# Attention steps through all heads of the first query tile, then all of the second, in an eight-core hybrid block

## The chip, the cores and the metric

The kernel runs as one program on the 8 cores of one Trainium2 chip. Each core computes two tiles of 128 rows of the output, and every core needs all 2048 keys and values, which it computes itself. The metric is the device time of the slowest core in microseconds (us).

## What is computed

The reference is one residual block. A normalised input is projected once; one branch is a gated causal convolution, the other is differential attention; both are projected, merged by gates, projected again, normalised and added to the input. The change lies in the attention and behind it:

```python
sc = einsum('bqhmd,bshmd->bhmqs', qi, k) * scale          # 4 heads, 2 maps each, 64 channels a map
sc = where(allowed, sc + bias, -inf)                      # bias by distance, mask by chunks of 64
p = softmax(sc, axis=-1)
p = p[:, :, 0] - lam * p[:, :, 1]                         # the difference of the two maps
o = einsum('bhqs,bshv->bqhv', p, v)                       # 128 value channels a head
o = rmsnorm(o, sub_g) * (1.0 - lambda_init)
y_a = (o.reshape(B, S, D_ATTN) * silu(z_a)) @ w_attn_proj
out = (gates[:, :, 0] * y_c + gates[:, :, 1] * y_a) @ w_out
x = x + rmsnorm(out, norm_post_g)
```

Core c owns query tiles c and c + 8. The first can see at most 1024 keys (2 blocks of 512), the second up to 2048 (4 blocks).

## The kernel before

Up to about 298 us a core projects its own rows and computes keys and values. Then come eight attention steps, one for each pair of own tile and head (`STEP_ORDER`, L87). `step_tile(s)` and `step_head(s)` read it, `key_blocks(s)` (L102) gives 2 blocks for the first tile (a **short** step) and 4 for the second (a **long** step), and `pieces(s)` (L110) cuts the scores into pieces (b, m): 1024 keys b of map m. A short step has 2 pieces, a long one 4. Everything else that depends on a step (which keys, the length of softmax, transposes and products with values, the order of PSUM banks in `place_jobs`) is derived from these. In the order before, the steps 0 to 7 are short, short, long, long, short, short, long, long.

A step s is a chain over the engines:

- PE `score` (L1928): 4 matmuls of 128x512 a piece, into PSUM banks 0 and 1 (map 0) or 2 and 3 (map 1). A second piece of the same map can only start when the first has been drained.
- DVE `add_distance` (L1323, instruction at L1333): adds the bias, writes the scores to SBUF, keeps the row maximum, drains the bank. DVE `negate_max` (L1339, instruction L1342).
- ACT `exps` (L995, instruction L1000): exponential of each map in place, with row sums.
- DVE `invert_sum` (L1347), `set_coefficient` (L1352), `subtract_maps` (L1355, instruction L1363): probs = map 0 + coefficient * map 1, one instruction for each 1024 keys.
- PE `turn_probs` (L1945, instruction L1803): transposes, a group of 4 for each 512 keys, into banks 4 and 5 alternately; ACT `copy_probs` (L1003, instruction L1010) copies each group out and so frees the bank.
- PE `times_values` (L1950, instruction L1960), then ACT `measure_out` (L1013, L1017), three small POOL instructions (`make_out_rstd`, L1132 to L1138), and DVE `gate_out` (L1367, L1371).

Each engine runs its own list in a fixed order, and nothing overtakes on an engine. The lists are staggered. In step s, PE does the scores of s, the transposes of s-2 and the values of s-2 (loop at L2007): first `FRONT[s]` pieces, then two groups of transposes (`TURNED`), then the other pieces, the other groups and the values. DVE does the adds of s, then `invert_sum(s-1)`, `negate_max(s)`, `set_coefficient(s-1)`, `gate_out(s-3)`, `subtract_maps(s-1)`. ACT (loop at L1042) does `exps(s-1)` for map 0 and map 1, `measure_out(s-3)`, `copy_probs(s-2)`; for a step in `COPIES_BETWEEN` (L117) the exponential of map 1 comes behind `copy_probs(s-2)`.

The last step is written out (L1655 on): DVE adds its first two pieces, does `invert_sum(6)`, `set_coefficient(6)`, `subtract_maps(6)`, `gate_out(4)`, adds the other two, then `gate_out(5)` and `negate_max(7)`; then `copy_attention(0)` and `split_attention(0)` make the operands of the first attention projection (`attention_out`, L1975), with splits of late weights among what follows.

Twelve late weight chunks (n = 0 to 11, 512 KB each; 0 to 3 are the attention projection, 4 to 11 the output projection) are loaded by SP (`load_late`, L669), split into a high part on ACT (L1038) and a low part on DVE (L1156, `late_lo`). Chunks 2 to 9 lie in the key strips, two to a head, and may be loaded once that head's last scores are done. `LATE_IN_STEP` says after which step ACT splits which chunk, `LATE_BY_STEP` which chunk DVE splits within a step. SP also spreads the queries of each step: `spread_query(s)` (L682), 8 small DMAs into one of two slots, which must wait for the last scores of step s-2; PE's first score of a step waits for it.

Of the kernel before, what the change touches and what calls it, by code (L numbers as in the profile page):

```python
# [15 lines left out]
N_HEADS = 4  # L16
# [13 lines left out]
OWN = 2  # L30
# [4 lines left out]
STEPS = OWN * N_HEADS  # L35
# [48 lines left out]
    return 2.0 ** (-8.0 * (head + 1) / N_HEADS)  # L84

STEP_ORDER = ((0, 0), (0, 1), (1, 0), (1, 1), (0, 2), (0, 3), (1, 2), (1, 3))  # L87

def step_tile(s):  # L90
    return STEP_ORDER[s][0]

def step_head(s):
    return STEP_ORDER[s][1]

# [5 lines left out]
def key_blocks(s):  # L102

    return (step_tile(s) + 1) * SEQ // OWN // BANK
# [5 lines left out]
def pieces(s):  # L110
    return [(b, m) for b in range(key_blocks(s) // PAIR) for m in range(MAPS)]

FRONT = {2: 2, 3: 2, 4: 2, 5: 1, 6: 2, 7: 2}
TURNED = 2

COPIES_BETWEEN = (4, 5)  # L117
SEAM = TILES - 2

# [36 lines left out]
def last_jobs():  # L157
# [3 lines left out]
    for s in range(2, STEPS):  # L161
        mine = scores_of(s)
        turns = [("p_t", s - 2, g) for g in range(key_blocks(s - 2))]
        jobs += mine[:FRONT[s]] + turns[:TURNED] + mine[FRONT[s]:] + turns[TURNED:]
        jobs.append(("pv", s - 2))
# [60 lines left out]
    return len([m for m in range(n + 1) if ring_slot(m) == ring_slot(n)])  # L226

LATE_BY_STEP = {4: 1, 5: 2}
LATE_IN_STEP = {2: (1,), 3: (2, 3), 4: (4,), 5: (5,), 7: (6, 7), 8: (8, 9), 9: (10, 11)}  # L230
DISTANCE_STEPS = 4 * SEQ // BANK

# [21 lines left out]
def program(nc, ctx, dram):  # L255
# [206 lines left out]
    def bank(job):  # L462
        b = PLACE[job][0]
        if job[0] == "s":
            return banks[:, b:b + PAIR, :].rearrange("p b c -> p (b c)")
        return banks[:, b, :]

    def wait_filled(engine, job):

        b, count = PLACE[job]  # L470
        engine.wait_ge(filled[b], count)
# [54 lines left out]
    def _(sp):  # L526
# [142 lines left out]
        def load_late(n):  # L669
            if n < 2:  # L670

                wait_filled(sp, ("v", 12 + n))
            elif n < 10:

                head = (n - 2) // 2
                wait_filled(sp, scores_of(max(s for s in range(STEPS) if step_head(s) == head))[-1])
            else:

                sp.wait_ge(probs_ready, map_parts(STEPS - 2))
            sp.dma_start(late_raw[n][:, :], dram["w_late"][n, :, :]).then_inc(late_loaded[n], 16)  # L680

        def spread_query(s):  # L682

            if s >= 2:

                wait_filled(sp, ("s", s - 2, *pieces(s - 2)[-1]))
            i, h = step_tile(s), step_head(s)
            for part, q in enumerate((q_hi, q_lo)):
                for m in range(MAPS):
                    rows = q[m * HEAD_DIM:(m + 1) * HEAD_DIM, h, i * P:(i + 1) * P].bitcast(F32)  # L690
                    for r in range(2):
                        sp.dma_start(q_parts[r * HEAD_DIM:(r + 1) * HEAD_DIM, s % 2, m, part, :].bitcast(F32), rows)\
                            .then_inc(q_spread[s % 2], 16)
# [3 lines left out]
        spread_query(1)  # L697
        load_late(0)
        load_late(1)
        spread_query(2)  # L700
        spread_query(3)
        load_late(2)
        load_late(3)
        spread_query(4)
        load_late(4)
        load_late(5)
        for s in range(5, STEPS):
            spread_query(s)
        for s in range(STEPS - 2, STEPS):
            sp.wait_ge(q_spread[s % 2], spread_turn(s))  # L710
        sp.dma_start(post_g[:, :], dram["norm_post"].to_broadcast((P, D_MODEL))).then_inc(post_g_loaded, 16)
# [30 lines left out]
    def _(act):  # L742
# [252 lines left out]
        def exps(s, maps=range(MAPS)):  # L995
            n = key_blocks(s) * BANK
            act.wait_ge(max_ready, s + 1)
            for m in maps:
                row = scores[:, s % 2, m, 0:n]
                nc.scalar.activation(row, row, ACT.Exp, bias=neg_max[:, s % 2, m:m + 1], scale=slope(step_head(s)),  # L1000
                                     accum_out=row_sum[:, s, m:m + 1]).then_inc(exp_ready, 1)

        def copy_probs(s):  # L1003
            if s >= 2:

                wait_filled(act, ("pv", s - 2))
            for g in range(key_blocks(s)):
                job = ("p_t", s, g)
                wait_filled(act, job)
                nc.scalar.copy(probs_t[s][:, 4 * g:4 * (g + 1), :].rearrange("p k c -> p (k c)"), bank(job))\  # L1010
                    .then_inc(drains(job), 1)

        def measure_out(s):  # L1013

            job = ("pv", s)
            wait_filled(act, job)
            nc.scalar.activation(bank(job)[:, P:2 * P], bank(job)[:, 0:P], ACT.Square,  # L1017
                                 accum_out=o_ssq[:, s:s + 1]).then_inc(o_ssq_ready, 1)
# [17 lines left out]
        def split_late(n):  # L1036
            act.wait_ge(late_loaded[n], 16)
            nc.scalar.copy(late_hi[n][:, :], late_raw[n][:, :]).then_inc(late_hi_ready, 1)  # L1038
# [3 lines left out]
        for s in range(2, STEPS):  # L1042
            exps(s - 1, (0,))
            if s not in COPIES_BETWEEN:
                exps(s - 1, (1,))
            if s >= 3:
                measure_out(s - 3)
            copy_probs(s - 2)
            if s in COPIES_BETWEEN:
                exps(s - 1, (1,))  # L1050
            for n in LATE_IN_STEP.get(s, ()):
                split_late(n)
# [3 lines left out]
        measure_out(STEPS - 2)  # L1056
        for n in LATE_IN_STEP[STEPS]:
            split_late(n)
        copy_probs(STEPS - 1)
        for n in LATE_IN_STEP[STEPS + 1]:  # L1060
            split_late(n)
# [92 lines left out]
    def _(dve):  # L1154
        def subtract_high(out, raw, high, signal):
            nc.vector.tensor_tensor(out, raw, high.bitcast(F32), ALU.subtract).then_inc(signal, 1)  # L1156
# [166 lines left out]
        def add_distance(s, b, m):  # L1323

            job = ("s", s, b, m)
            if b > 0:
                wait_drained(dve, ("s", s, b - 1, m))
            elif s >= 2:

                dve.wait_ge(probs_ready, map_parts(s - 2))  # L1330
            wait_filled(dve, job)
            first = (SEQ // OWN) * (OWN - 1 - step_tile(s)) + b * PAIR * BANK
            nc.vector.tensor_tensor_reduce(out=scores[:, s % 2, m, b * PAIR * BANK:(b + 1) * PAIR * BANK],  # L1333
                                           in0=bank(job), in1=distance[:, first:first + PAIR * BANK], scale=1.0,
                                           scalar=row_max[:, s % 2, b - 1, m:m + 1] if b > 0 else -3e38,
                                           op0=ALU.add, op1=ALU.max,
                                           accum_out=row_max[:, s % 2, b, m:m + 1]).then_inc(drains(job), 1)

        def negate_max(s):  # L1339
            for m in range(MAPS):  # L1340
                wait_drained(dve, ("s", s, key_blocks(s) // PAIR - 1, m))
            nc.vector.tensor_scalar(neg_max[:, s % 2, :], row_max[:, s % 2, key_blocks(s) // PAIR - 1, :],  # L1342
                                    -slope(step_head(s)), None, ALU.mult).then_inc(max_ready, 1)

        def invert_sum(s):
            dve.wait_ge(exp_ready, MAPS * (s + 1))
            nc.vector.reciprocal(coef[:, s, 0:1], row_sum[:, s, 1:2]).then_inc(coef_step, 1)  # L1347
# [27 lines left out]
        def copy_attention(i):  # L1375
            wait_filled(dve, ("o_t", i))
            nc.vector.tensor_copy(attn_hi[:, i, :, :].rearrange("p c n -> p (c n)"), bank(("o_t", i)))\
                .then_inc(attn_hi_ready, 1)
# [6 lines left out]
        def split_late(n):  # L1385
            dve.wait_ge(late_hi_ready, n + 1)
            subtract_high(late_lo[n][:, :], late_raw[n][:, :], late_hi[n][:, :], late_lo_ready)
# [253 lines left out]
        for s in range(2, STEPS - 1):  # L1641
            for piece in pieces(s):
                add_distance(s, *piece)
            if s in LATE_BY_STEP:
                split_late(LATE_BY_STEP[s])
            invert_sum(s - 1)
            negate_max(s)
            set_coefficient(s - 1)
            if s >= 3:
                gate_out(s - 3)  # L1650
            subtract_maps(s - 1)
            if s == 5:
                split_late(3)

        last = STEPS - 1  # L1655
        for piece in pieces(last)[:FRONT[last]]:
            add_distance(last, *piece)
# [3 lines left out]
        gate_out(last - 3)  # L1661
        for piece in pieces(last)[FRONT[last]:]:
            add_distance(last, *piece)
        gate_out(last - 2)
        negate_max(last)

        copy_attention(0)
        split_attention(0)
        split_late(4)
# [31 lines left out]
    def _(pe):  # L1701
# [305 lines left out]
        for s in range(2, STEPS):  # L2007
            mine = pieces(s)
            for piece in mine[:FRONT[s]]:
                score(s, *piece)  # L2010
            turn_probs(s - 2, end=TURNED)
            for piece in mine[FRONT[s]:]:
                score(s, *piece)
# [85 lines left out]
```

## Time and profile before

| | us |
|---|---|
| median of 3 runs (409.82 to 410.27) | 410.1 |
| the profiled execution, its own time | 411.52 |
| its span, slowest core (core 2) | 409.7 |
| spans of the 8 cores | 405.6 to 409.7 |
| busy PE / DVE / ACT / POOL | 397.5 / 280.4 / 197.1 / 57.8 |

The granted TensorE clock was 0.997 to 0.999 on the cores. All rows below are of core 2. A row of the timeline is: start in us, length in us, engine, line, operation, tile written and read, count, and in brackets the idle time of the engine before it with what ended it. A length of merged matmuls includes the modelled end of the last one, so the start of the next group tells how long a group took.

### The profile page before, as it was taken

What the parts mean: (1) busy time and instruction counts of PE and PEld (TensorE: products, weight loads), DVE (VectorE), ACT (ScalarE), POOL (GpSimd) and SP (SyncE); (2) the same over time, 40 slices, a digit from 0 to 9 for tenths busy, and PEclk for the clock granted to TensorE, in tenths of its full rate; (3) what the DMA queues carried; (4) which work ended last, traced back from release to release, by engine and by line L of the source; (5) the groups of instructions that cost most, each with busy time, mean ns of one, the idle gap of its engine ahead of it and who ended that gap; (6) DMA issues with size and microseconds to landing.
All of it is one profiled execution on the core that took longest, in us unless ns stands there. A gap on an engine that the chain in (4) does not pass through costs nothing.

```text
span 409.7 us, 5517 instructions; the slowest of 8 cores (405.6 to 409.7 us)
## 1 busy us (share of the span) xinstructions
PE 397.5 (97%) x2075; PEld 338.7 (83%) x2075; DVE 280.4 (68%) x466; ACT 197.1 (48%) x298; POOL 57.8 (14%) x93
## 2 busy tenths in 40 slices
PE   7999999999999999999999999999999999999994
PEld 7989988888887888888888888888888878798783
DVE  1866999999979879636423163258548999989342
ACT  3756978718465363256044251122124786865120
POOL 0002204362013000300021020100000121323000
PEclk9999999999999999999999999999999999999999
DMA  7999764835786576100384411120120531665011
GB/s 182 311 342 329 259 222 160 269 124 174 223 304 237 205 260 229 52 2 0 92 297 176 129 53 51 53 61 16 53 77 26 187 97 49 234 188 204 22 53 52
DMA packets 23987, 61.98 MB, mean 151 GB/s; under 512 B 3084, under 2 KB 8472, under 8 KB 23832
## 3 DMA queue, kind: packets, MB, share of 16 engines
q1 hardware_dynamic: 22808, 60.32, 44.3%
q10 hardware_dynamic: 1152, 1.30, 1.4%
q8 instruction: 17, 0.28, 0.3%
q14 instruction: 10, 0.08, 0.1%
HBM read 55.31 MB, written 4.20 MB: 145 GB/s over the span
## 4 chain that ended last, share of the span: by engine, by line
PE 65%; DVE 15%; ACT 7%; DMA 6%; issue 4%; SPq 1%; POOL 0%; DVEq 0%; POOLq 0%; ACTq 0%
PE banks L1721 42%; PE banks L1833 16%; DMA b_raw<-w_early 4%; PE banks L1803 3%; ACT scores L1000 3%; PE banks L1940 2%; DVE w_lo L1156 2%; DVE kv_lo L1190 2%; PE banks L1960 2%; DMA w_raw<-w_early 2%; DVE conv_out L1237 2%; SPq L531 1%; DVE late_lo L1156 1%; DVE scores L1333 1%; ACT probs_t L1010 1%
## 5 line engine op out<-in xcount | busy, mean ns | idle before, releaser
L1721 PE MATMUL banks<-kv_hi,x_parts 128*128 128x512 f32 x320 | 98.7, 389 | 0.0
L1721 PEld LDWEIGHTS banks<-kv_hi,x_parts 128*128 128x128 f32 x320 | 59.9, 188 | 12.3
L1721 PE MATMUL banks<-kv_lo,x_parts 128*128 128x512 f32 x160 | 62.3, 389 | 0.0
L1833 PE MATMUL banks<-x_parts,kv_hi 128*128 128x512 f32 x192 | 59.5, 391 | 0.0
L1156 DVE TENSOR_TENSOR w_lo<-w_raw,w_hi 128x1024 fp32r<-128x1024 f32 x36 | 43.2, 1218 | 9.2 <-ACT w_hi L767 6.9
L1237 DVE SCALAR_TENSOR_TENSOR conv_out<-conv_in,small_all,conv_out 128x256 f32<-128x256 f32 x120 | 49.0, 476 | 0.0
L767 ACT CAST w_hi<-w_raw 128x1024 fp32r<-128x1024 f32 x32 | 33.0, 1046 | 19.1 <-DMA w_raw<-w_early 19.0
L1833 PEld LDWEIGHTS banks<-x_parts,kv_hi 128*128 128x128 f32 x192 | 35.7, 188 | 7.5
L1833 PE MATMUL banks<-x_parts,kv_lo 128*128 128x512 f32 x96 | 37.4, 389 | 0.0
L1721 PEld LDWEIGHTS banks<-kv_lo,x_parts 128*128 128x128 f32 x160 | 30.0, 188 | 6.3
L1000 ACT ACTIVATE scores<-scores,neg_max 128x1024 f32<-128x1024 f32 (+1 forms) x16 | 25.2, 1577 | 16.6 <-DVE neg_max L1342 16.6
L1156 DVE TENSOR_TENSOR x_parts<-x_raw,x_parts 128x1024 fp32r<-128x1024 f32 x16 | 19.3, 1222 | 19.1 <-ACT x_parts L782 19.1
L1721 PE MATMUL banks<-w_hi,own_hi 128*128 128x512 f32 x80 | 31.7, 396 | 0.6 <-DVE w_lo L1156 0.6
L840 ACT CAST keys<-k_rows 64x512 fp32r<-64x512 f32 x24 | 14.9, 619 | 35.2 <-DVE k_rows L1299 34.9
L1721 PE MATMUL banks<-w_hi,own_lo 128*128 128x512 f32 x80 | 31.5, 394 | 0.0
L1721 PE MATMUL banks<-w_lo,own_hi 128*128 128x512 f32 x80 | 31.5, 394 | 0.0
L1249 DVE TENSOR_SCALAR values<-banks,value_scale 128x512 f32<-128x512 f32 x16 | 12.0, 749 | 27.1 <-PE banks L1721 18.8
L782 ACT CAST x_parts<-x_raw 128x1024 fp32r<-128x1024 f32 x16 | 16.8, 1048 | 24.3 <-DMA x_raw<-x_cols 24.1
L1940 PE MATMUL banks<-keys,q_parts 128*128 128x512 f32 x96 | 25.9, 406 | 0.3 <-DVE row_max L1333 0.3
L1308 DVE TENSOR_TENSOR keys<-k_rows,keys 64x512 fp32r<-64x512 f32 x24 | 16.5, 686 | 12.5 <-ACT keys L840 12.2
L1096 POOL TENSOR_SCALAR mean_sq<-ssq 128x1 f32<-128x1 f32 x16 | 10.1, 633 | 101.4 <-ACT rows_late L787 58.6
L1960 PE MATMUL banks<-values,probs_t 128*128 128x128 f32 x192 | 23.1, 275 | 0.0
(181 smaller groups left out, 759.8 us busy)
## 6 DMA issues: line engine op xcount, KB each, us to landing
w_raw<-w_early SPq DMA_DIRECT2D x32, 512.0 KB, 6.3
x_raw<-x_cols SPq DMA_DIRECT2D x16, 512.0 KB, 4.1
late_raw<-w_late SPq DMA_DIRECT2D x12, 512.0 KB, 4.2
kv_raw<-w_early SPq DMA_DIRECT2D x8, 512.0 KB, 13.7
rows_early<-x_rows SPq DMA_DIRECT2D x8, 512.0 KB, 5.9
rows_late<-x_rows SPq DMA_DIRECT2D x8, 512.0 KB, 5.1
w_raw<-w_early SPq DMA_DIRECT2D x8, 256.0 KB, 9.3
b_raw<-w_early SPq DMA_DIRECT2D x4, 512.0 KB, 16.3
```

The costliest lines, as they stand in the source:

```text
L767: nc.scalar.copy(w_hi[slot][:, :], w_raw[slot][:, :]).then_inc(w_hi_ready, 1)
L782: nc.scalar.copy(x_high(t), x_raw[SLOT[t]][:, :, :]).then_inc(x_hi_ready, 1)
L840: nc.scalar.copy(keys[rows, h, m, group_columns(g)], k_rows[rows, n % 2, :]).then_inc(kt_hi_ready, 1)
L1000: nc.scalar.activation(row, row, ACT.Exp, bias=neg_max[:, s % 2, m:m + 1], scale=slope(step_head(s)), accum_out=row_sum[:, s, m:m + 1]).th ...
L1156: nc.vector.tensor_tensor(out, raw, high.bitcast(F32), ALU.subtract).then_inc(signal, 1)
L1237: nc.vector.scalar_tensor_tensor(out=dst, in0=src, scalar=taps[:, c, tap:tap + 1], in1=dst, op0=ALU.mult, op1=ALU.add).then_inc(conv_step, 1)
L1308: done = nc.vector.tensor_tensor(keys[low, h, m, group_columns(g)], k_rows[high, n % 2, :], keys[high, h, m, group_columns(g)].bitcast(F32 ...
L1721: done = nc.tensor.matmul(out, a, w, start=first and part == 0, stop=last and part == 2)
L1803: done = nc.tensor.transpose(out[:, j * width:(j + 1) * width], source, ident[:, :])
L1833: done = nc.tensor.matmul(out.rearrange("p (a b n) -> p a b n", a=2, b=2), w[:, k, cols], x, start=k == 0 and part == 0, stop=k == KD - 1 ...
L1940: done = nc.tensor.matmul(out[:, half * BANK:(half + 1) * BANK], q_parts[:, s % 2, m, part, :], keys[:, step_head(s), m, block * BANK:(blo ...
L1960: done = nc.tensor.matmul(out[:, 0:P], probs_t[s][:, k, :], values[:, k, step_head(s) * P:(step_head(s) + 1) * P], start=k == 0, stop=k == ...
```

## The change

The steps now go through the four heads of the first tile and then through the four of the second, so steps 0 to 3 are short and 4 to 7 long. `FRONT[5]` becomes 2, since step 5 is long now. `COPIES_BETWEEN` names the steps 6 and 7 where it named 4 and 5. A head's last scores now fall in step 4, 5, 6 or 7 (before: 2, 3, 6, 7), so SP issues chunks 2 and 3 behind the queries of step 6 and chunks 4 and 5 behind those of step 7; ACT splits chunks 2, 3, 4 and 5 in steps 5, 6, 6 and 7; DVE splits chunk 1 in step 3, chunk 2 in step 6, and chunk 3 between `negate_max(7)` and `copy_attention(0)`.

```diff
-STEP_ORDER = ((0, 0), (0, 1), (1, 0), (1, 1), (0, 2), (0, 3), (1, 2), (1, 3))
+STEP_ORDER = tuple((i, h) for i in range(OWN) for h in range(N_HEADS))
...
-FRONT = {2: 2, 3: 2, 4: 2, 5: 1, 6: 2, 7: 2}
+FRONT = {2: 2, 3: 2, 4: 2, 5: 2, 6: 2, 7: 2}
...
-COPIES_BETWEEN = (4, 5)
+COPIES_BETWEEN = (6, 7)
...
-LATE_BY_STEP = {4: 1, 5: 2}
-LATE_IN_STEP = {2: (1,), 3: (2, 3), 4: (4,), 5: (5,), 7: (6, 7), 8: (8, 9), 9: (10, 11)}
+LATE_BY_STEP = {3: 1, 6: 2}
+LATE_IN_STEP = {2: (1,), 5: (2,), 6: (3, 4), 7: (5, 6, 7), 8: (8, 9), 9: (10, 11)}
...
         load_late(1)
-        spread_query(2)
-        spread_query(3)
+        for s in range(2, STEPS - 1):
+            spread_query(s)
         load_late(2)
         load_late(3)
-        spread_query(4)
+        spread_query(STEPS - 1)
         load_late(4)
         load_late(5)
-        for s in range(5, STEPS):
-            spread_query(s)
...
             subtract_maps(s - 1)
-            if s == 5:
-                split_late(3)
...
         negate_max(last)
 
+        split_late(3)
         copy_attention(0)
         split_attention(0)
         split_late(4)
```

## Rows read from the trace of the kernel before

**Rows 1.** Windows: bounds, length, busy us (instructions) by engine, clock, DMA share, GB/s

```profile
313.16:334.46 21.30, 20.76 (x137) 17.60 (x136) 19.19 (x35) 16.28 (x24) 2.32 (x6) 1.00 0.40 132
334.46:356.08 21.62, 21.00 (x139) 17.74 (x138) 21.03 (x36) 16.36 (x30) 5.41 (x9) 1.00 0.32 98
356.08:375.00 18.92, 17.91 (x135) 16.38 (x134) 17.28 (x27) 14.05 (x23) 3.94 (x7) 1.00 0.64 216
```

**Rows 2.** Timeline of DVE, steps 2 to 7: adds, subtractions, a split, waits

```profile
314.37 1.22 DVE L1333 CUSTOM_DVE_ANT_0 scores<-banks,distance 128x1024 f32<-128x1024 f32 x1 [0.26 <-PE banks L1940]
...
324.02 1.28 DVE L1333 CUSTOM_DVE_ANT_0 scores<-banks,distance,row_max 128x1024 f32<-128x1024 f32 x1 [0.26 <-PE banks L1940]
...
327.14 2.47 DVE L1363 SCALAR_TENSOR_TENSOR probs<-scores,coef 128x1024 f32<-128x1024 f32 x2
...
331.94 1.22 DVE L1156 TENSOR_TENSOR late_lo<-late_raw,late_hi 128x1024 fp32r<-128x1024 f32 x1
333.78 0.16 DVE L1347 RECIPROCAL coef<-row_sum 128x1 f32<-128x1 f32 x1 [0.62 <-ACT scores L1000]
...
353.33 0.16 DVE L1347 RECIPROCAL coef<-row_sum 128x1 f32<-128x1 f32 x1
...
356.77 0.35 DVE L1371 SCALAR_TENSOR_TENSOR attn_gate<-banks,o_rstd,attn_gate 128x128 f32<-128x128 f32 x1 [0.45 <-POOL o_rstd L1138]
...
359.71 0.15 DVE L1342 TENSOR_SCALAR neg_max<-row_max 128x2 f32<-128x2 f32 x1
```

**Rows 3.** Timeline of PE: scores, transposes, values

```profile
322.67 2.34 PE L1940 MATMUL banks<-keys,q_parts 128*128 128x512 f32 x8 [0.15 <-DVE row_max L1333]
324.87 2.02 PE L1960 MATMUL banks<-values,probs_t 128*128 128x128 f32 x16
...
330.02 1.12 PE L1803 MATMUL banks<-ident,probs 128*128 128x128 f32 x8 [0.39 <-ACT probs_t L1010]
330.97 3.74 PE L1960 MATMUL banks<-values,probs_t 128*128 128x128 f32 x32
334.46 1.17 PE L1940 MATMUL banks<-keys,q_parts 128*128 128x512 f32 x4
```

**Rows 4.** Timeline of ACT: one exponential, two copies, two splits

```profile
327.00 2.02 ACT L1000 ACTIVATE scores<-scores,neg_max 128x2048 f32<-128x2048 f32 x1
...
329.29 1.07 ACT L1010 COPY probs_t<-banks 128x512 f32<-128x512 f32 x2
...
354.43 1.99 ACT L1038 CAST late_hi<-late_raw 128x1024 fp32r<-128x1024 f32 x2
```

**Rows 5.** Timeline of POOL: the quickest and the slowest `make_out_rstd`

```profile
324.47 0.34 POOL L1132 TENSOR_SCALAR o_eps<-row_sum,lam 128x1 f32<-128x1 f32 x1 [61.94 <-ACT banks L1017]
...
325.26 0.55 POOL L1138 TENSOR_TENSOR o_rstd<-o_var,minus_half 128x1 f32<-128x1 f32 x1
...
353.68 0.34 POOL L1132 TENSOR_SCALAR o_eps<-row_sum,lam 128x1 f32<-128x1 f32 x1 [7.97 <-ACT banks L1017]
...
355.34 1.40 POOL L1138 TENSOR_TENSOR o_rstd<-o_var,minus_half 128x1 f32<-128x1 f32 x1
```

**Rows 6.** Timeline of SP's queue: issues of one `spread_query`

```profile
318.89 2.40 SPq L692 DMA_DIRECT2D q_parts<-q_hi  x4
321.33 2.98 SPq L692 DMA_DIRECT2D q_parts<-q_lo  x4
```

**Rows 7.** Issue to landing of the queries' DMAs, by tile `q_parts`

```profile
DMA to landing us min/median/max: 1.7/1.9/3.9
```

**Rows 8.** Issue to landing of the late weights, by tile `late_raw`

```profile
DMA to landing us min/median/max: 3.1/4.2/7.0
```

**Rows 9.** Timeline of DVE behind `negate_max(7)`: splits of chunks 4 and 5

```profile
362.22 2.35 DVE L1156 TENSOR_TENSOR late_lo<-late_raw,late_hi 128x1024 fp32r<-128x1024 f32 x2
```

**Rows 10.** Timeline of PE behind it: first projection matmul, one wait

```profile
362.39 0.48 PE L1721 MATMUL banks<-late_hi,attn_hi 128*128 128x512 f32 x1
...
372.70 0.66 PE L1803 MATMUL banks<-ident,mixed 128*128 128x128 f32 x4 [0.62 <-DVE mixed L1397]
```

## The prediction

> **What bounds the kernel now.** I read the windows first. In 313.16 to 356.08 us, the loop over steps 2 to 7, PE looks full, but so does DVE: 19.2 of 21.3 us and 21.0 of 21.6 [rows 1]. Then I read the timelines of both side by side, asking of each bracket which wait ends last. DVE starts the first add of step 2 at 314.37 and `negate_max(7)` at 359.71 [rows 2]; in these 45.3 us its waits are three of 0.25 to 0.33 us for a score piece (one is shown, at 324.02), 0.62 for an exponential, two small issue gaps of 0.3 together and 0.45 for POOL [rows 2], 2.2 us in all. PE meanwhile waits in small pieces for DVE or ACT (0.15 and 0.39 are shown) [rows 3]. So DVE sets the pace here, and PE and ACT follow it. Behind that, the first attention projection starts at 362.39, right after DVE has its operands ready at 362.22, and PE then runs to the end with one wait of 0.62 us, again for DVE [rows 9, 10]. Nothing in that tail absorbs a delay: what `negate_max(7)` and `copy_attention(0)` are late by, the end is late by. The question is what the new order does to DVE's waits between 314.37 and there.
>
> **What the change does not alter: the work.** In the loop and the last step, the scores are those of steps 2 to 7 (four long, two short in either order), the subtractions those of steps 1 to 6 (three long, three short in either order), the transposes and values those of steps 0 to 5 (two long, four short). The steps 0 and 1 and all before them are the same, and so is what remains after step 7. DVE's busy time differs only by chunk 3, whose split leaves the loop: 1.15 us (a row of 1.22, of which 0.07 overlaps the next) [rows 2]. `copy_attention(0)` does not come earlier, because its place in the lists is fixed, though head 3 of the first tile is done two steps sooner. It is only the waits that change.
>
> **Where the waits go.** Durations: an add takes 1.15 to 1.2 us and a subtraction 1.2 a half [rows 2]. From a piece's first matmul to the add that waits for it takes 1.35 us (322.67 to 324.02) [rows 2, 3]; a piece occupies PE 0.9, two groups of transposes 0.85 to 0.95, long values 3.5 [rows 3]. A long exponential takes 2.1 us a map with its sum read, two copies 1.05, two splits of a late chunk 2.0 [rows 4].
>
> Before, each long step overlaps a short one two steps away. Now steps 2 and 3 overlap short with short, and 6 and 7 long with long. I carried the lists of PE, DVE and ACT forward from 313.16 with these durations; the stations are these.
>
> Steps 2 and 3. PE has no second pair of pieces to put between transposes and values, so it waits about 0.5 us for the copies in each. Step 3's first score starts at 318.0, its add at 319.35, where DVE was free from 318.6: wait 0.75. The split of chunk 1 follows, and `negate_max(3)` is at 323.0.
>
> Steps 4 and 5. Here DVE has a long step's four adds beside a short step's transposes, as before; the second pair of pieces waits for banks, and DVE for the piece, 0.35 and 0.3. `negate_max(5)` is at 337.3 and the subtraction of step 4 runs from 337.9 to 340.3.
>
> Step 6. The second pair of pieces can only start once DVE has drained the banks (341.6 and 342.7). The third and fourth transpose groups stand behind them on PE (343.7 to 344.55), the copies behind those (345.4), and since step 6 is in `COPIES_BETWEEN`, map 1's exponential of step 5 behind the copies: 345.4 to 347.5. DVE has two more adds and the split of chunk 2 to do, until 346.65; then `invert_sum(5)` waits 0.9. With 0.3 for the first piece and 0.25 of issue gaps this is 1.45.
>
> Step 7. DVE finishes subtraction 5 at 350.9, adds the first two pieces until 353.25, and then wants `invert_sum(6)`, which needs map 1's exponential of step 6. That one stands behind the copies of step 5, these behind the transposes, these behind the second pair of pieces, and the last of these waits for the bank that DVE frees at 353.25. From there it is a fixed loop: piece 0.9, transposes 0.85, last copy 0.9, exponential 2.1, with signals 4.85 us, in which DVE has nothing it may do (its other two adds stand behind the subtraction). Before, exponential and add of step 7 ran side by side and `invert_sum(6)` came at 353.33 with no wait worth a bracket [rows 2]. So 4.85.
>
> Sum of waits: 0.75 + 0.35 + 0.3 + 1.45 + 4.85 = 7.7, against 2.2 before; less 1.15 of work. `negate_max(7)` moves by 7.7 - 2.2 - 1.15 = **4.35 us**, to about 364.1.
>
> **Behind negate_max(7).** ACT now splits chunks 5, 6 and 7 (3.0 us, before two chunks 2.0 [rows 4]) ahead of `measure_out(5)` and the copies of step 6, 358.05 to 361.05. PE's last two transpose groups of step 6 wait for these copies, and with them the first half of the values and the transposes of the attention output, which PE ends at 365.1. DVE fills that time with chunk 3 (364.3 to 365.4), which so costs next to nothing; `copy_attention(0)` and the split end at 366.8 (before 362.22 [rows 9]). With that cover gone chunk 3 would cost its 1.15. The shift is **4.5 us**, and from there on all lists are the old ones, DVE without a gap up to the wait at 372.70 [rows 10].
>
> **SP's queue and the late chunks.** One `spread_query` holds SP for 5 us (2.40 + 2.98 at most) [rows 6] and lands 1.9 us later, 1.7 to 3.9 [rows 7]. Step 4's queries are issued from 315.2, landed at 322.1, wanted at 322.8: no wait at the median, up to 1.3 with a landing of 3.9. Chunk 2 now stands behind the queries of step 6: issued 333.7, landed 337.9 at the median of 4.2, between 336.8 and 340.7 by 3.1 and 7.0 [rows 8]. ACT wants it at 335.9 and waits with step 5's exponential behind it and the copies behind that; those copies are wanted at 343.7 and come at 342.5, so the median costs 0 and the worst landing 1.3 us. I take 0, by the median. Chunks 3 to 7 land well ahead of their splits. Both ends stay in the range.
>
> **POOL.** `gate_out(5)` stands right before `negate_max(7)` and needs POOL's three instructions: 1.35 us at best, 3.05 at worst [rows 5]. The slow case ran beside DVE's subtraction (behind the row at 353.33 [rows 2]), the quick one beside adds. In the forecast POOL runs from 361.3 beside adds of step 7, so I take 1.35 (no wait); with 3.05 `gate_out(5)` waits 0.5. The Trainium skill (SBUF — State Buffer, Who interferes with whom) says that a DVE instruction with two SBUF inputs contends with a GpSimd instruction that reads SBUF, and one with at most one such input does not; the subtraction has two and the add one, the trace agrees with 3.05 and 1.35, and by the rule the sum has no 0.5 either.
>
> **Rivals.**
>
> A, *the loop of step 7 closes shorter* and the result ends on the other side. Nothing fixes that PE reaches the second pair of pieces as late as DVE's second add; if the exponential of step 6 were ready when DVE asks, as at 353.33 before [rows 2], the 4.85 go, and with other waits no longer than before the chunk's 1.15 us are left as a gain: 409.0. It decides at one point, whether `copy_probs(5)` ends by about 351. Against it: the fourth piece needs the bank of DVE's second add, in program order behind the subtraction, so the copies can't end before 355. Chance 0.04.
>
> B, *the tail has slack that I overlook*, about 4 us of it, and the time stays within 0.2%: 410.1. Against it: DVE has no bracket from 362.22 to the wait of PE at 372.70, and PE's tail has only that 0.62 [rows 9, 10]. Chance 0.04.
>
> C, *signals are cheaper and lists tighter than I took them*: with no time for crossings between engines the same walk gives 2.5 us, 412.6. This is the low bound. Chance of about that, 0.17.
>
> D, *late transfers decide*: chunk 2 and the queries land at their slow ends, and POOL is slow: 4.5 + 1.3 + 0.6 + 0.5, 417.0. The 0.6 is what DVE sees of the queries' 1.3, as it is busy until 324.9 anyway. For it: SP's queue is denser in the short steps. Chance 0.15.
>
> E, *PE's clock*: in steps 6 and 7 PE would wait four times for 1.1 to 1.7 us, where the longest wait that a row of before shows is 0.62 [rows 10] and the granted clock is 1.00 in each window [rows 1]. Were it halved over the 3.5 us of values behind such a wait, it would cost up to 3.5 us: 418.1. The Trainium skill (TensorE: Matmul & The Clock Gate, HAM oscillation) describes such a fall behind idle stretches; these rows show none. Chance 0.03.
>
> **How the numbers follow.** The span goes from 409.7 to 414.2. The profiled execution itself took 411.52, but the median of the runs is 410.1, 0.4 over the span, so I forecast 410.1 + 4.5 = **414.6 us**, 1.1% slower, chance 0.57 for within about 1.3 us of it. The range takes in C's bound and D's: 412.0 to 417.2. A difference under 0.2% (0.8 us) is about what a measurement of this kernel can't tell from none. Faster 0.04 (A), same 0.05 (B and a remnant of C), slower 0.91.
>
> **What would show it.** The timeline of DVE should have a bracket of 4 to 5 us before `invert_sum(6)`, put down to ACT's exponential, near 358; one near 1 before `invert_sum(5)`; and one near 0.75 before the add of step 3. `negate_max(7)` near 364.2, `late_lo` of chunk 3 right behind it, the first matmul with `attn_hi` near 366.9, and the stretch from there to the end as long as before (47.3 us). ACT should show a wait of about 2 us for chunk 2. I am wrong if the bracket at `invert_sum(6)` is small, if brackets end on DMA in PE's scores, or if the tail shortens.

## The result, and the profile after

| us | before | after |
|---|---|---|
| median of 6 runs | 410.19 (409.82 to 410.65) | 414.85 (413.8 to 431.69) |
| the profiled execution, its own time | 411.52 | 414.9 |
| its span, slowest core (core 2) | 409.7 | 413.1 |
| spans of the 8 cores | 405.6 to 409.7 | 409.7 to 413.1 |
| ratio after to before | | 1.0105 (95%: 1.0088 to 1.0123) |

By the ratio the changed kernel is 1.05% slower, 4.3 us; the medians differ by 4.66. Busy times are the same to 0.7 us on PE, DVE and ACT (398.2, 280.5 and 197.1 us), so nearly all of the change is waits. In some executions a few cores run at a lower clock for part of the time and take longer (4% in one of the six after); the ratios leave these executions out, and in the last group of runs below (e9 to e12), where most had some, only cores at full clock are compared, without a ratio.

The cores' spans differ because their first add of step 2 falls at different times (310.4 to 314.4 us before, 310.6 to 313.4 after); the change alters nothing ahead of it. So I compare two stretches that start there: to `negate_max(7)`, and to the first matmul with `attn_hi`, which opens the tail. The tail itself is 47.1 to 47.7 us on every core of both kernels. On core 2 the stretches were 45.34 and 48.02 us before (314.37 to 359.71 [rows 2] and to 362.39 [rows 10]).

The timeline of DVE on core 2 after, columns as before; line numbers are two or three lower than before:

```profile
312.48 1.22 DVE L1331 CUSTOM_DVE_ANT_0 scores<-banks,distance 128x1024 f32<-128x1024 f32 x1 [0.26 <-PE banks L1937]
...
317.55 1.22 DVE L1331 CUSTOM_DVE_ANT_0 scores<-banks,distance 128x1024 f32<-128x1024 f32 x1 [0.92 <-PE banks L1937]
...
345.46 0.16 DVE L1345 RECIPROCAL coef<-row_sum 128x1 f32<-128x1 f32 x1 [0.95 <-ACT scores L998]
...
349.76 1.22 DVE L1331 CUSTOM_DVE_ANT_0 scores<-banks,distance 128x1024 f32<-128x1024 f32 x1
350.90 0.08 DVE L1331 DVE_READ_ACCUMULATOR2_ANT row_max<- 128x1 f32 x1
355.81 0.17 DVE L1345 RECIPROCAL coef<-row_sum 128x1 f32<-128x1 f32 x1 [4.82 <-ACT scores L998]
...
361.38 0.34 DVE L1369 SCALAR_TENSOR_TENSOR attn_gate<-banks,o_rstd,attn_gate 128x128 f32<-128x128 f32 x1
361.65 0.16 DVE L1340 TENSOR_SCALAR neg_max<-row_max 128x2 f32<-128x2 f32 x1
361.71 1.22 DVE L1154 TENSOR_TENSOR late_lo<-late_raw,late_hi 128x1024 fp32r<-128x1024 f32 x1
364.46 0.69 DVE L1375 CAST attn_hi<-banks 128x512 fp32r<-128x512 f32 x1 [1.53 <-PE banks L1800]
```

DVE's wait of 4.82 us before `invert_sum(6)`, put down to ACT's exponential, answers to the row at 353.33 that had none [rows 2]. `negate_max(7)` is 49.17 us behind the first add of step 2, 3.83 more than before.

ACT in step 7 shows the loop that makes this wait: exponential of map 0, two copies, 2.17 us idle for the transposes, two copies, and only then map 1's exponential.

```profile
347.21 2.00 ACT L998 ACTIVATE scores<-scores,neg_max 128x2048 f32<-128x2048 f32 x1
...
349.48 1.06 ACT L1008 COPY probs_t<-banks 128x512 f32<-128x512 f32 x2
352.71 1.07 ACT L1008 COPY probs_t<-banks 128x512 f32<-128x512 f32 x2 [2.17 <-PE banks L1800]
353.67 2.01 ACT L998 ACTIVATE scores<-scores,neg_max 128x2048 f32<-128x2048 f32 x1
```

PE from step 6 on, in the same core:

```profile
339.54 2.35 PE L1937 MATMUL banks<-keys,q_parts 128*128 128x512 f32 x8 [1.37 <-DVE row_max L1331]
...
349.90 2.34 PE L1937 MATMUL banks<-keys,q_parts 128*128 128x512 f32 x8 [0.86 <-DVE row_max L1331]
...
357.66 1.09 PE L1800 MATMUL banks<-ident,probs 128*128 128x128 f32 x8 [0.97 <-DVE probs L1361]
359.50 1.79 PE L1800 MATMUL banks<-ident,probs 128*128 128x128 f32 x8 [0.75 <-ACT probs_t L1008]
361.08 2.90 PE L1957 MATMUL banks<-values,probs_t 128*128 128x128 f32 x16
363.82 0.60 PE L1800 MATMUL banks<-ident,attn_gate 128*128 128x128 f32 x4
...
365.97 0.48 PE L1718 MATMUL banks<-late_hi,attn_hi 128*128 128x512 f32 x1
```

The transposes at 359.50 and the values at 361.08 take 1.79 and 2.90 us where the same forms took 1.12 and 2.02 before [rows 3]. The windows say why (core 2, then core 4 of the same execution; the third number from the right is the granted clock):

```profile
358.00:361.00 3.00, 2.25 (x15) 2.04 (x14) 3.00 (x5) 2.37 (x6) 1.15 (x3) 0.78 0.00 0
361.00:363.00 2.00, 2.00 (x11) 2.00 (x10) 1.93 (x5) 1.73 (x3) 0.00 (x0) 0.50 0.23 16
363.00:366.00 3.00, 3.00 (x29) 3.00 (x28) 1.50 (x3) 2.92 (x4) 0.00 (x0) 0.99 0.47 90
```
```profile
358.00:361.00 3.00, 2.25 (x19) 1.97 (x20) 3.00 (x5) 2.68 (x7) 1.15 (x3) 1.00 0.00 0
361.00:363.00 2.00, 2.00 (x20) 2.00 (x19) 2.00 (x5) 1.40 (x2) 0.00 (x0) 1.00 0.08 15
```

On core 2 TensorE ran at 0.50, its lower level of 1.2 GHz, for about three us behind the waits at 357.66 and 359.50, and then came back. Cores 0 and 5 did the same; the other five did not. So the loss has two parts:

| stretch from the first add of step 2, us | to `negate_max(7)` | to the first `attn_hi` matmul |
|---|---|---|
| before, all 8 cores | 45.30 to 45.34 | 47.99 to 48.02 |
| after, cores 1, 3, 4, 6, 7 | 49.17 to 49.19 | 51.91 to 51.94 |
| after, cores 0, 2, 5 (clock falls) | 49.15 to 49.17 | 53.49 to 53.50 |

**3.9 us** on every core, and 1.6 us more where the clock falls. The slowest core of an execution may or may not be one of those: in the five executions that the ratio counts it has a mean clock of 0.993 in three, shares the longest span with such a core in the fourth, and has 0.997 in the fifth. So the medians moved by 4.66 and not by 5.5.

### The profile page after: what moved, and what is told of

It is laid out like the page before. It is cut to its first block, busy times and chain, and to the rows that moved or that the text cites. A ratio compares the mean times of both kernels' runs of the same rounds, so it can differ in the third digit from the quotient of the medians.

```text
span 413.1 us, 5517 instructions; the slowest of 8 cores (409.7 to 413.1 us)
## 1 busy us (share of the span) xinstructions
PE 398.2 (96%) x2075; PEld 340.1 (82%) x2075; DVE 280.5 (68%) x466; ACT 197.1 (48%) x298; POOL 54.8 (13%) x93
## 4 chain that ended last, share of the span: by engine, by line
PE 76%; DVE 12%; issue 5%; ACT 4%; DMA 2%; POOL 0%; DVEq 0%; POOLq 0%; ACTq 0%
PE banks L1718 47%; PE banks L1830 16%; PE banks L1937 4%; PE banks L1747 3%; PE banks L1800 2%; DVE kv_lo L1188 2%; PE banks L1957 2%; DVE probs L1361 2%; DMA own_all<-own_first 2%; DVE scores L1331 1%; DVE w_lo L1154 1%; DVE late_lo L1154 1%; ACT scores L998 1%; ACT probs_t L1008 1%; ACT late_hi L1036 1%
## 5 line engine op out<-in xcount | busy, mean ns | idle before, releaser
L1957 PE MATMUL banks<-values,probs_t 128*128 128x128 f32 x192 | 24.2, 283 | 0.7 <-ACT probs_t L1008 0.7
L1957 PEld LDWEIGHTS banks<-values,probs_t 128*128 128x128 f32 x192 | 23.4, 199 | 1.3 <-issue 1.1
```

Source lines behind the costliest of these rows:

```text
L1957: done = nc.tensor.matmul(out[:, 0:P], probs_t[s][:, k, :], values[:, k, step_head(s) * P:(step_head(s) + 1) * P], start=k == 0, stop=k == ...
```

## The experiments

All stretches below are read from the timelines of all cores as in the table above; "the stretch" is the one to the first `attn_hi` matmul. Ratios are to the kernel before on the same chip, with 95% intervals. e1 to e4 ran on one chip, e5 to e8 on a second and e9 to e12 on a third. On the first two the granted clock is 0.81 for parts of the first 250 us, so total times are longer, but from step 2 on they run at 1.00 as here. The control e5, the changed kernel again on the second chip, has the same 51.9 us; on the chip of e1 to e4 only e4, which adds idle products, stands beside them, with 51.9 us too.

**e1, both exponentials first, in all steps.** On the changed kernel:

```diff
-COPIES_BETWEEN = (6, 7)
+COPIES_BETWEEN = ()
```

> The changed kernel with COPIES_BETWEEN empty: in every step both exponentials run before the copies. Theory L (the loop): the 4.82 us before invert_sum(6) at 355.81 and the 0.95 before invert_sum(5) at 345.46 come from map 1's exponential standing behind the copies. Then both brackets fall under 0.5 us, negate_max(7) comes some 4 us earlier (49.2 us behind the first add of step 2 now, about 45 then), the first matmul with attn_hi about 3 us earlier than the 51.9 us it takes now on a core at full clock (about 49), because PE then has to wait for copies instead; no core's clock falls below 0.997; the time is 411.0 us (410.3 to 412.0). Rival S (short beside short): the loss lies in steps 2 to 5 and in SP's queue, and in the late chunks; then the time stays within 0.7 us of 414.8. Rival P (PE order): PE's last transposes now wait for copies behind both exponentials and give back all that DVE gains: 414 or more.

Measured: ratio 1.0035 (1.002 to 1.005), `negate_max(7)` at 45.32 to 45.35, stretch 49.31 to 49.34. The brackets before both `invert_sum` are gone; a new one stands before `gate_out(5)`, on core 4:

```profile
361.87 0.16 DVE L1345 RECIPROCAL coef<-row_sum 128x1 f32<-128x1 f32 x1
...
369.53 0.35 DVE L1369 SCALAR_TENSOR_TENSOR attn_gate<-banks,o_rstd,attn_gate 128x128 f32<-128x128 f32 x1 [2.01 <-POOL o_rstd L1136]
```

Theory L holds for 2.6 of the 3.9 us, and rival S falls as an account of the whole. P holds in part: 5.8 us of DVE's waits went and 2.0 came back, since the values of step 5, which `gate_out(5)` needs, now come later than DVE. 1.3 us stay lost. They stand behind `negate_max(7)`, which is back at the 45.3 us of the kernel before: the first `attn_hi` matmul follows it by 3.99 us and not by 2.69, and DVE waits 1.2 us for PE there.

**e2, the copies between only in step 6.** `COPIES_BETWEEN = (6,)`.

> The changed kernel with COPIES_BETWEEN = (6,): only step 7's exponentials run side by side again. Theory L: the bracket before invert_sum(6) falls from 4.82 to under 0.6 us, the one of 0.95 before invert_sum(5) stays; first attn_hi matmul about 2.3 us earlier than 51.9 (49.6); time about 411.7 us (411.0 to 412.6), 0.5 to 1 over the kernel with none. Rival S: 414.8, no change. Rival P: 414 or more.

Measured: ratio 1.0059 (1.0042 to 1.0076), stretch 50.5 us (50.8 on one core), 0.95 before `invert_sum(5)` still there, 0.33 before `invert_sum(6)`, and a new 1.24 before `gate_out(5)`. So step 7's place is worth 1.4 us and step 6's 1.2 us. I had expected 2.3 for step 7: I had not followed PE, which takes over as the bound once DVE's wait is gone.

**e3, the same placing in the old order.** On the kernel before:

```diff
-COPIES_BETWEEN = (4, 5)
+COPIES_BETWEEN = (4, 5, 7)
```

> The kernel before (old order of steps) with step 7 added to COPIES_BETWEEN: (4, 5, 7). Theory L says that the wait is long only where the step whose copies come first is a long one, since only then do its last transposes stand behind the second pair of score pieces. In the old order step 5 is short, its transposes are all ahead: the bracket before invert_sum(6) becomes about 1.3 us, the time 411.5 us (410.9 to 412.2). Rival B: putting the copies between costs its 4.8 us by itself, whatever the order: 415.

DVE on core 1:

```profile
361.58 0.16 DVE L1347 RECIPROCAL coef<-row_sum 128x1 f32<-128x1 f32 x1 [1.49 <-ACT scores L1000]
```

Measured: the bracket is 1.49 us, the stretch 48.51 to 49.11, the ratio 1.0021 (1.0008 to 1.0035). Rival B falls: the same placing makes DVE wait 4.8 us where the transposes of a long step's second half stand behind the second pair of pieces of another long step, and 1.5 where the step two before is short. In the stretch the 1.5 us cost 0.5 on seven of the eight cores.

**e7, two of ACT's splits later.** On the changed kernel `LATE_IN_STEP` has `7: (5,), 8: (6, 7, 8, 9)`.

> The changed kernel with ACT's splits of chunks 6 and 7 moved from step 7 to behind measure_out(6). In step 7 ACT then splits one chunk (1.0 us) ahead of the copies of step 6 instead of three (2.9). Theory L: those copies wait for the transposes anyway, and these for the subtraction at 357.66, so the copies come only some 0.5 us earlier, the wait of 0.75 before the transposes at 359.50 nearly goes, and the stretch is 51.4 to 51.6 us instead of 51.9 at full clock; ratio 1.008 to 1.011. Rival A (ACT's late splits are a second bound): the stretch falls by about 1.9 us, to 50.

```profile
367.70 1.09 PE L1800 MATMUL banks<-ident,probs 128*128 128x128 f32 x8 [0.97 <-DVE probs L1361]
369.18 1.11 PE L1800 MATMUL banks<-ident,probs 128*128 128x128 f32 x8 [0.39 <-ACT probs_t L1008]
```

DVE of the same core (core 0):

```profile
371.70 0.15 DVE L1340 TENSOR_SCALAR neg_max<-row_max 128x2 f32<-128x2 f32 x1
371.76 1.21 DVE L1154 TENSOR_TENSOR late_lo<-late_raw,late_hi 128x1024 fp32r<-128x1024 f32 x1
372.90 0.68 DVE L1375 CAST attn_hi<-banks 128x512 fp32r<-128x512 f32 x1
373.61 0.69 DVE L1154 TENSOR_TENSOR attn_lo<-banks,attn_hi 128x512 fp32r<-128x512 f32 x1
```

Measured: PE's wait before the second transposes fell from 0.75 to 0.39, but the stretch was 51.83 to 51.87 us and the ratio 1.0092 (1.0067 to 1.0117). Both expectations miss. PE was ready 0.3 us earlier, and then waited for DVE, which goes from `negate_max(7)` through chunk 3 and two operations on the attention output, without a wait from 371.70 to the first `attn_hi` matmul at 374.36: chunk 3 is hidden only as long as PE is late. The changed kernel itself has nothing to spare there at full clock; on core 4 of its profiled execution DVE goes from chunk 3 into `copy_attention(0)` with no bracket either, and e7 gained no more than the step from 2.74 to 2.66 us behind `negate_max(7)`:

```profile
361.93 1.22 DVE L1154 TENSOR_TENSOR late_lo<-late_raw,late_hi 128x1024 fp32r<-128x1024 f32 x1
363.09 0.69 DVE L1375 CAST attn_hi<-banks 128x512 fp32r<-128x512 f32 x1
```

**e8, chunk 2 before the queries.** On the changed kernel SP issues `load_late(2)` ahead of `spread_query(6)`.

> The changed kernel with SP issuing chunk 2 ahead of the queries of step 6, not behind them. ACT's wait of 1.75 us for it at 335.43 goes. The recorded working had that wait at no cost, since the copies behind it are wanted later: the stretch stays at 51.9 us (full clock) and the ratio within 0.1% of e5's. Rival Q (SP's denser queue is part of the loss): the stretch falls by up to 1.75 us.

Measured: ACT's wait for chunk 2 is gone, the stretch is 51.90 to 51.94 us, the ratio 1.0086 (1.0066 to 1.0107). Chunk 2's lateness costs the changed kernel nothing, and rival Q falls.

**e6, e1 with chunk 1 earlier on DVE.** `COPIES_BETWEEN = ()`, `LATE_BY_STEP = {6: 2}`, and:

```diff
             subtract_maps(s - 1)
+            if s == 2:
+                split_late(1)
```

> The changed kernel with COPIES_BETWEEN empty and chunk 1's split on DVE moved from step 3 to the end of step 2, where DVE has a wait of 0.92 us. Theory D: what e1 still lost (49.33 against 48.02 us in the stretch) is DVE falling behind in steps 4 and 5, where a long step's four adds stand beside a short step's transposes, so that PE waits 1.37 us for a bank in step 6, and then PE alone setting the pace where long stands beside long. Taking 0.9 us off DVE's path before step 4 then brings PE's wait in step 6 to about 0.5 and the stretch to 48.4 (48.2 to 48.8), the ratio to about 1.001. Rival: the rest of e1's loss is behind PE's wait, in ACT's chunks 5, 6 and 7 and POOL's wait before gate_out(5) (2.01 us); then the stretch stays at 49.3 and the ratio at 1.0035.

On core 4, DVE, then PE:

```profile
327.78 1.22 DVE L1331 CUSTOM_DVE_ANT_0 scores<-banks,distance 128x1024 f32<-128x1024 f32 x1 [0.68 <-PE banks L1939]
```
```profile
319.60 2.02 PE L1959 MATMUL banks<-values,probs_t 128*128 128x128 f32 x16 [0.33 <-ACT probs_t L1008]
...
324.68 2.02 PE L1959 MATMUL banks<-values,probs_t 128*128 128x128 f32 x16 [0.33 <-ACT probs_t L1008]
...
344.48 2.34 PE L1939 MATMUL banks<-keys,q_parts 128*128 128x512 f32 x8 [1.36 <-DVE row_max L1331]
```

Measured: 49.10 to 49.14 us on four cores, 49.5 to 50.7 on the others, ratio 1.0039 (1.0023 to 1.0056). That is nearer to the rival's 49.3 and 1.0035 than to 48.4 and 1.001. PE's wait in step 6 did not shrink. In steps 2 and 3 PE sets the pace (it waits for copies with nothing to put between), so that DVE's freed time became a wait of 0.68 us before step 4. This step of theory D fell. On the four other cores chunk 2 landed late and ACT, then the copies, then PE waited, as on core 7:

```profile
342.22 1.05 ACT L1036 CAST late_hi<-late_raw 128x1024 fp32r<-128x1024 f32 x1 [3.83 <-DMA late_raw<-w_late]
```

What e8 showed to be free in the changed kernel is a bound once the copies stand behind both exponentials.

**e12, the best placing I found for the new order.** `COPIES_BETWEEN = ()`, `FRONT[3] = 1`, `LATE_BY_STEP = {}`, and chunks 1 and 2 split on DVE between the last add of step 7 and `gate_out(5)`.

> The new order with COPIES_BETWEEN empty, FRONT[3] = 1 (step 3's transposes between its two pieces, so that the second piece covers the copies) and DVE's splits of chunks 1 and 2 both moved behind the last adds of step 7, where e1 had a wait of 2.01 us. Theory D (the pairing of short with short and long with long costs about 1 us that no placing gives back, as DVE is the bound in steps 4 and 5 and PE in 6 and 7): the stretch is 48.8 us (48.6 to 49.1), the ratio 1.002. Rival: with DVE's splits all in waits the new order is as good as the old, 48.0 us and 1.000, or better.

On core 4, PE:

```profile
337.11 2.35 PE L1939 MATMUL banks<-keys,q_parts 128*128 128x512 f32 x8 [1.37 <-DVE row_max L1331]
...
359.30 0.50 PE L1720 MATMUL banks<-late_hi,attn_hi 128*128 128x512 f32 x1
```

Measured: on cores at full clock 48.81 to 48.85 us where ACT waited 1.3 to 1.8 us for chunk 2 (cores 4, 6, 7), 49.25 to 49.76 where it waited 2.5 to 3.0 (cores 0, 1, 5). Even the best cores are 0.8 us behind the old order's 48.0; the rival falls. Issuing chunk 2 first in this version was not tried.

**e11, chunk 3's place alone, in the old order.**

```diff
-            if s == 5:
-                split_late(3)
...
+        split_late(3)
         copy_attention(0)
```

> The kernel before (old order) with one part of the change alone: DVE's split of chunk 3 moved from step 5 to between negate_max(7) and copy_attention(0). In step 5 it stands in a gap anyway (the add behind it waits for its piece until 343.64, the split ends 343.87), and at its new place DVE waits 1.02 us for the transposed attention output. By my theory the place of chunk 3 costs and gains nothing: the stretch from the first add of step 2 to the first attn_hi matmul is 48.0 us (47.8 to 48.3), the ratio 0.999 to 1.001. Rival: DVE is short of time everywhere, and the 1.15 us less in the loop come out as a gain of about 1 us.

Measured: 47.92 to 48.15 us on the cores at full clock (0, 1, 6, 7). DVE's freed time became a bracket of 0.87 us before the first add of step 6. The split's place costs and gains nothing.

**e4, e5, e9 and e10, the clock.** e4 and e10 are the changed kernel with idle products on PE, whose banks the next product overwrites, so that nothing else is computed; e5 and e9 are the changed kernel itself. e4 and e5 ran on different chips; e9 and e10 ran on the same one.

```diff
+        def fill(job, n):
+            out = claim(job)
+            for _ in range(n):
+                nc.tensor.matmul(out[:, 0:P], ones[:, :], ones[:, :], start=True, stop=True)
...
+            if s >= 6:
+                fill(("pv", s - 2), 10 - s)
             for piece in mine[FRONT[s]:]:
                 score(s, *piece)
...
+        fill(("p_t", STEPS - 2, 0), 4)
         turn_probs(STEPS - 2)
```

> The changed kernel with idle products on PE (ones times ones, 128x128, overwritten afterwards, so nothing is computed differently) ahead of the second pieces of steps 6 (4 products) and 7 (3) and ahead of the transposes of step 6 (4), each into a bank that is free then; they lie in waits of 1.37, 0.86 and 0.97 us. Theory C (clock): on some cores the granted clock falls behind these waits (0.50 in 361 to 363 us on core 2) and costs 1.6 to 2.7 us between the first add of step 2 and the first attn_hi matmul; with the waits filled no core falls under 0.997, that stretch is 51.9 us on every core, and the time is 413.9 us (413.3 to 414.5). Rival N: the clock falls whatever PE does in those waits, and the time stays at 414.8, or rises by up to 0.5 because products run over the end of a wait.

> The changed kernel once more, beside the others of this group. By theory C (the clock falls on some cores behind PE's waits in steps 6 and 7) the stretch from the first add of step 2 to the first attn_hi matmul is 51.9 us on cores at full clock and 53.4 to 53.6 on those that fall, some of each; the ratio to the kernel before is 1.010 to 1.013. If instead every core shows 51.9 us, the idle products of e4 did nothing, and the fall is an event of single executions.

Measured: 51.90 to 51.93 us with products (e4, ratio 1.0101, 1.0086 to 1.0115) and 51.89 to 51.94 without (e5, 1.009, 1.0068 to 1.0113). No core of the profiled executions fell behind the waits in either, so this pair said nothing on theory C. It does give the order's cost alone: 0.9% with 3.9 us in the stretch and no fall. The pair was run again, both on the third chip:

> The changed kernel a third time, to see whether the clock falls in steps 6 and 7 on this chip. By theory C some cores need 53.4 to 53.6 us from the first add of step 2 to the first attn_hi matmul and the ratio is 1.010 to 1.013; if no core's clock falls there, all show 51.9 us and the ratio is 1.009.

> The changed kernel with idle products in PE's waits of steps 6 and 7, beside e9. By theory C all cores show 51.9 us even where e9 has cores at 53.5, and the ratio is 0.002 or so under that of e9. If e9 shows no fall, this run shows only that the products cost nothing: 51.9 us, ratio 1.009.

Core 1 of e9, then core 1 of e10, in windows of one us:

```profile
357.00:358.00 1.00, 0.33 (x4) 0.09 (x1) 1.00 (x3) 1.00 (x5) 0.34 (x1) 1.00 0.00 0
358.00:359.00 1.00, 0.92 (x5) 0.95 (x6) 1.00 (x3) 0.42 (x1) 0.81 (x2) 0.59 0.00 0
359.00:360.00 1.00, 1.00 (x7) 1.00 (x6) 1.00 (x3) 0.61 (x2) 0.00 (x0) 0.50 0.06 16
```
```profile
357.00:358.00 1.00, 0.28 (x3) 0.04 (x1) 1.00 (x3) 1.00 (x5) 0.38 (x2) 1.00 0.00 0
358.00:359.00 1.00, 0.96 (x9) 0.93 (x10) 1.00 (x3) 0.68 (x2) 0.77 (x2) 1.00 0.00 0
359.00:360.00 1.00, 1.00 (x12) 1.00 (x11) 1.00 (x3) 0.78 (x2) 0.00 (x0) 1.00 0.00 0
```

The products ahead of the transposes at 356.19 in e10 lie where e9 has its wait of 0.97 us:

```profile
355.05 1.06 PE L2001 MATMUL banks<-ones 128*128 128x128 f32 x8
356.19 1.09 PE L1800 MATMUL banks<-ident,probs 128*128 128x128 f32 x8
358.04 1.11 PE L1800 MATMUL banks<-ident,probs 128*128 128x128 f32 x8 [0.75 <-ACT probs_t L1008]
```

Core 1 needed 53.49 us in e9 and 51.92 in e10; the other cores 51.90 to 51.93 in both. One core is little, but each execution lists its cores' mean clocks. Of those of 0.99 or more, 6 of 32 in e9 had 0.994 or less, none of 40 in e10, and none of 54 of the kernel before on that chip; of the changed kernel's first six executions it was 12 of 46. In the profiled executions of e9 and of the changed kernel's first run, every core that fell behind these waits had 0.992 or 0.993, and no other one of 0.99 or more was under 0.995. So theory C is well supported: the fall comes with the changed kernel's waits on PE, and is absent where they are filled, except that one wait need not be (the 0.75 us above are still there in e10). A mean clock does not say where in an execution the clock fell, and such readings are not wholly confined to these waits: 1 of 36 in e11, in the old order, where core 0 of the profiled execution has no wait of PE over 0.44 us in these steps, and 1 of 46 in e12, whose longest wait is 1.37.

## Why the prediction was right, and where it was not

The time, 414.85 against 414.6, is nearer than its parts: one term was too large and a rival that I gave 0.03 took place. That the two nearly cancel is luck.

**DVE as the bound, equal work, no slack in the tail**: right. Busy times are unchanged and the tail is 47.1 us on core 2 where it was 47.3.

**The loop of step 7**: right in place and size, 4.82 us measured for 4.85. The wait is not what it costs, though: with it gone (e2) the stretch is only 1.4 us shorter, and with step 6's gone too (e1) 2.6, because DVE then waits for what PE delivers, at `gate_out(5)` and behind `negate_max(7)`. Step 6: 0.95 before `invert_sum(5)` for 0.9. Steps 3, 4 and 5: 0.92, 0.25 and 0.26 for 0.75, 0.35 and 0.3. All brackets sum to 7.45 us for 7.7.

**The sum to `negate_max(7)`**: 3.83 for 4.35. The brackets account for 0.25 of that (I had counted issue gaps in step 6 that did not come back); the other 0.27 lies in gaps too small for a bracket, which I did not carry.

**Chunk 3 hidden**: right at full clock, but with nothing to spare (core 4, shown with e7). The 1.53 us of wait behind it in core 2's timeline stand only on the three cores whose clock fell. **Behind `negate_max(7)`** at full clock: 2.74 us for 2.68 before, so +0.06 where I had put +0.15. The order alone therefore costs 3.9 us where the forecast had 4.5.

**Chunk 2 at no cost**: right for this kernel (ACT waited 1.75 us at 335.43, e8), not for its variants (e6, e12). **POOL**: right; its three instructions took 1.34 us (358.98 to 360.32), beside adds, and `gate_out(5)` has no bracket. The Trainium skill's rule on two SBUF inputs (SBUF — State Buffer, Who interferes with whom) agrees with that.

**Rival E, the clock**: this is the step that failed. I had it as 0.03 and "these rows show none"; it took place on 3 of 8 cores of the profiled execution at 1.6 us each. I put down to it the part of the slowdown beyond 3.9 us, which is 0.4 by the ratio or 0.76 by the medians. e5, whose profiled execution has no fall, has the lower ratio of 1.009, but its interval and that of 1.0105 overlap, so this share is not shown apart from the noise. The price was too high as well: PE's waits were 0.75 to 1.37 us for the 1.1 to 1.7 given, and a fall cost 1.6 for up to 3.5. The rows of before could not show it, since their waits are shorter and fewer; that was a reason for a larger chance, not for a small one. The Trainium skill (TensorE: Matmul & The Clock Gate, HAM oscillation), cited beside it, describes a fall behind idle stretches; in this the trace agrees, with waits of 0.97 and 0.75 us. **Rival C** was half right: signals were a little cheaper than I took them. A, B and D did not happen.

What stays open is the last 0.8 to 1.3 us of e1 and e12. My account is that in steps 4 and 5 DVE has a long step's adds while PE has a short one's transposes, and in 6 and 7 PE has both long, so that first one and then the other is the bound, where the old order pairs long with short in most steps. The brackets fit that. From PE's first scores of step 2 to the first `attn_hi` matmul, with the same work, PE's sum to 1.54 us before (core 2), 2.58 in e1 and 2.26 in e12 (core 4 of each), so they hold 1.0 of e1's 1.3 us and 0.7 of e12's 0.8. The largest is the one of 1.36 or 1.37 in step 6, for a bank that DVE has yet to drain; e1, e6 and e12 all have it, and behind it PE has only one more, of 0.38 or 0.39. But no run isolates it. No version of the new order that was tried beats the kernel before.

## What to carry to other kernels

When only an order changes, sum the waits of the engine that sets the pace, not the work, and do not take a wait's length for its worth, as another engine may be close behind (4.8 us here, worth 1.4); and look for a closed loop in the fixed lists (here add, score, transposes, copies, exponential, add), whose length is a sum of durations that the old trace already has. A rule for placing one step ahead of another holds for the neighbours it was made with: "copies before the second exponential" made DVE wait 1.5 us beside a short step and 4.8 beside a long one. And where a change adds waits of about one us on PE, give the clock a price and a chance of its own.

## What the runs showed of the hardware that I had not expected

TensorE fell to half clock (0.50) behind waits of 0.97 and 0.75 us with 3.5 us of dense values before them, on some cores and in some executions only, and came back within about three us; each fall cost 1.6 us. With eight idle instructions (four products) ahead of the transposes and 14 more in steps 6 and 7, none of e10's 40 mean clocks of 0.99 or more shows it, though the wait of 0.75 us was still there.

On the chips of e1 to e4 and of e5 to e8 the granted clock was 0.81 in parts of the first 250 us, while it was 1.00 there on all cores of the first profiled executions of both kernels. On the third chip some cores show it and others do not: first core 0 of e4, then cores 2 and 0 of e9 (third number from the right is the clock).

```profile
20.00:21.00 1.00, 1.00 (x8) 1.00 (x7) 1.00 (x2) 0.99 (x2) 0.00 (x0) 0.81 0.93 315
```
```profile
20.00:60.00 40.00, 40.00 (x251) 38.74 (x251) 32.07 (x58) 26.65 (x38) 6.25 (x8) 0.81 0.89 295
20.00:60.00 40.00, 40.00 (x270) 38.13 (x270) 33.19 (x60) 29.12 (x41) 4.21 (x8) 1.00 0.90 295
```

